# Four overlaps in a two-layer hybrid backbone: a joined opening block, recurrence operands beside the input projection, recurrence output beside the output projection, layer 1's filter beside its modulation

### What is the reference?

```python
for i in range(DEPTH):                       # DEPTH = 2
    sh1, sc1, g1, sh2, sc2, g2 = jnp.split(silu(c) @ mod_w[i] + mod_b[i], 6, axis=-1)   # modulation
    hl = rmsnorm(xl, norm1_g[i]) * (1.0 + sc1) + sh1      # the same for the context with c_ctx
    zl, zc = hl @ w_in[i], hc @ w_in[i]                   # input projection, 2688 columns
    # columns: Hyena (6 tiles of 128) | r, k, v (6) | LoRA inputs (3) | attention q, k, v (6)
    hy = hyena_mix(short_conv3(zl[hyena]), hyena_filter(...), hy_bias)     # filter from a small sine network
    rw = rwkv7_mix(...)          # operands: kk normalised per head, decay = exp(-exp(w)), a = sigmoid(..)
                                 # then the scan in both directions, a group norm, a bonus, a gate
    at = windowed_gqa(...)
    xl = xl + g1 * (concat([rmsnorm(hy), rw, rmsnorm(at)]) @ w_out[i])     # output projection
    h2 = rmsnorm(xl, norm2_g[i]) * (1.0 + sc2) + sh2
    xl = xl + g2 * peer_ffn(h2)  # per token 8 x 16 experts: rows of u and v gathered from HBM
return rmsnorm(xl, final_g)
```

### What does the change do?

- `Constants`, `Modulation(0, 0)` and the first `Norm` share one block (before: a block with the first two, all eight modulation weights buffered, then a block for the norm). Six weight buffers instead of eight. The small parameter loads move from the SP queue (two layers separately) to the GpSimd queue (both layers at once, 19 of them). TensorE waits for them ahead of the first modulation product. The loads of the norm's block (input weights, filter tables, bases, LoRA weights) follow the modulation's in the SP queue.
- `RwkvOperands` of the two mixers without expert rows run in the input projection's block, at marks 0.47 to 1.0, with results in an idle buffer. The projection takes its column groups in the order 2, 3, 4, 5, 6, 0, 1. The operands use two PSUM banks twice, so direction 1 waits for ScalarE's sigmoids of direction 0.
- `RwkvOutput` and `OutputProjection` share one block in all three places. The projection takes the inner tiles in the order 0, 1, 4, 5, 6, 7, 2, 3 and both token tiles in turn; tiles 2 and 3 wait for the recurrence's result.
- The filter spectrum of layer 1 moves from the context's projection (45 rows) to the block of `Modulation(1, 0)` (30 rows).
- The plan that divides rows of `peer_v` between PE and DVE: `(6, 6), (12, 2)` becomes `(18, 3)`, in eighths for PE.

```diff
 class Phase:
     def run(...)
-        marks = sorted(((k + 0.5) / s.steps, n) for n, s in enumerate(stages) for k in range(s.steps))
+        marks = sorted((s.span[0] + (s.span[1] - s.span[0]) * (k + 0.5) / s.steps, n) for n, s in enumerate(stages) for k in range(s.steps))
...
 class Constants(Stage):
-    steps = 1
+    steps = 2
+    span = (0.0, 0.1)
     def sync(self, sp):
-        mod.first_loads(sp)
-        sp.wait_ge(self.zeroed, 2)
-        for dst, src in self.wide:
-            sp.dma_start(dst, src).then_inc(self.rows_in, 16)
...
     def gpsimd(self, po):
+        po.wait_ge(self.zeroed, 3)
+        for dst, src in self.wide:
+            po.dma_start(dst, src).then_inc(g.params_in, 16)
     def tensor(self, pe):
...
+        yield
         pe.wait_ge(self.cond_done, 1)
-        for n in range(mod.count):
-            mod.product(pe, n)
-        pe.wait_ge(self.rows_in, 16 * len(self.wide))
+        pe.wait_ge(g.params_in, 16 * len(self.wide))
         for l in range(DEPTH):
-            pe.transpose(self.ps[:, l, 0:P], self.rows[:, l, :], g.ident[:]).then_inc(self.tp_done, 1)
+            mm = pe.transpose(self.ps[:, (1 + l) * P:(2 + l) * P], self.rows[:, l, :], g.ident[:])
+        mm.then_inc(self.tp_done, 1)
...
 class RwkvOperands(Stage):
+        if projection:
+            self.span = (0.47, 1.0)
+            self.banks = [g.rows.acc[:, n, :].rearrange("p (a c) -> p a c", a=2) for n in range(2)] * 2
+            self.kps = self.banks[0]
     def tensor(self, pe):
+        if self.projection:
+            pe.wait_ge(self.projection.evac, self.projection.cols.index(LORA0 + 1) + 1)
         for d in range(2):
+            if d and self.projection:
+                pe.wait_ge(self.sig_done, 1)
...
+        if self.projection:
+            pe.wait_ge(self.sig_done, 2)
...
 class RwkvOutput(Stage):
+    span = (0.0, 0.7)
     def sync(self, sp):
-        for k in range(0, KD, 2):
+        for k in OutputProjection.ORDER[::2]:
...
 class OutputProjection(Stage):
-    steps = 3
+    steps = 8
+    ORDER = (0, 1, 4, 5, 6, 7, 2, 3)
     def tensor(self, pe):
         broadcast_row(pe, g, self.gps, 2, 1 - self.w).then_inc(self.gate_in, 1)
-        for t in range(2):
-            for k in range(KD):
...
+        for n in range(0, KD, 2):
+            for t in range(2):
+                if t and n == 0:
+                    pe.wait_ge(self.gate_out, 1)
+                for k in self.ORDER[n:n + 2]:
+                    if t == 0:
+                        pe.wait_ge(g.w_out_in[k // 2], 16 * g.w_out_loads)
+                    if k == 2 and t == 0:
+                        pe.wait_ge(self.mixed, 1)
...
+                yield
...
 def mixers(nc, g, l, w, rows):
-    idle = [] if any(rows.values()) else [(g.rows.ring, 2)]
+    idle = [] if any(rows.values()) else [(g.rows.ring[:, HELD:, :], 2), (g.h_rows, 2)]
...
+                    if first:
+                        modulation, constants = Modulation(ph, 0, 0, 6, g.rows.acc[:, 1:2, :]), Constants(ph)
+                        norm = Norm(ph, w, 0, rows_of_h, HT, [(constants.x_in, 32), (modulation.finished, 1)])
+                        modulation.span, norm.span = (0.1, 0.7), (0.7, 1.0)
+                        ph.run(constants, modulation, norm, begin=loads)
...
+                    columns = Projection(ph, l, w, HT, weights)
+                    ph.run(columns, *([RwkvOperands(ph, l, lora, columns)] if idle else []), *([FilterSpectrum(ph, l, tables, bases)] if tables else []),
...
-            with phase(nc, g) as ph:
-                ph.run(RwkvOperands(ph, l, lora), rows=rows["operands"])
+            if not idle:
...
+                with phase(nc, g) as ph:
+                    ph.run(RwkvOperands(ph, l, lora), rows=rows["operands"])
...
-                    ph.run(RwkvOutput(ph, l, lora), rows=rows["rwkv_out"])
-                with phase(nc, g) as ph:
-                    ph.run(OutputProjection(ph, w), rows=rows["out"])
+                    recurrence = RwkvOutput(ph, l, lora)
+                    ph.run(recurrence, OutputProjection(ph, w, recurrence.mixed), rows=rows["out"])
...
 def program(nc, dram, out):
-        with phase(nc, g) as ph:
-            ph.run(Constants(ph, Modulation(ph, 0, 0, KD)))
...
-            ph.run(Modulation(ph, 1, 0, 6), rows=CONTEXT["scale"], head=5)
+            tables, bases = FilterTables(g, keep, 1), Bases(g, keep, False)
+            with phase(nc, g, [(g.S, 2)]) as ph:
+                ph.run(FilterSpectrum(ph, 1, tables, bases, own=True), Modulation(ph, 1, 0, 6), rows=CONTEXT["scale"], head=5)
...
-LATENT = dict(norm1=5, project=38, hyena=14, attend=28, operands=9, chunks=40, rwkv_out=6, out=12, norm2=5, select=87, after=8, lead=12)
+LATENT = dict(norm1=5, project=38, hyena=14, attend=28, operands=9, chunks=40, out=18, norm2=5, select=87, after=8, lead=12)
-PLAN = [(87, 7), (5, 6), (38, 4), (14, 5), (28, 5), (9, 6), (40, 5), (6, 6), (12, 2), (5, 6), (99, 7),
+PLAN = [(87, 7), (5, 6), (38, 4), (14, 5), (28, 5), (9, 6), (40, 5), (18, 3), (5, 6), (99, 7),
```

More of the change, by code:

```diff
@@ L283, in __init__ @@
         rows = self.rows
[L284 to L298, removed]
+        for name, r in sorted(ROWS.items(), key=lambda item: not item[0].startswith("hy_")):
+            src = g.dram[name]
+            if name in ("hy_b1", "hy_b2"):
+                self.wide.append((rows[r:r + 1, :, 0:64], src.rearrange("l (a n) -> a l n", a=1)))
+            elif name == "hy_freq":
+                self.wide.append((rows[r:r + 2, :, 0:64], src.rearrange("l k n -> k l n")))
+            elif name == "rw_r_k":
+                self.wide.append((rows[r:r + 2, :, :], src.rearrange("l (a h) n -> a l (h n)", h=2)))
+            elif name in ("conv_w", "rw_w0", "rw_a0"):
+                for k in range(src.shape[1]):
+                    flat = src[:, k, :].rearrange("l (a n) -> a l n", n=P)
+                    self.wide.append((rows[r + k * flat.shape[0]:r + (k + 1) * flat.shape[0], :, :], flat))
+            else:
+                flat = src.rearrange("l (a n) -> a l n", n=P)
+                self.wide.append((rows[r:r + flat.shape[0], :, :], flat))
         self.cond_rows = [(self.crow[0:KD, :], g.dram["c"].rearrange("b (a n) -> (b a) n", n=P)),
@@ L340, in tensor @@
         yield
     def vector(self, ve):
-        g, mod = self.g, self.mod
+        g = self.g
         step = chained(ve, self.v_done)
         ve.wait_ge(self.silu_done, 1)
[L346 to L352, removed]
@@ L353, in vector @@
-        ve.wait_ge(self.loaded, 16 * (2 + len(self.consts) + DEPTH))
+        ve.tensor_tensor(g.cond[:, :, 0:2], g.cond[:, :, 0:2], self.ps[:, 0:2 * KD].rearrange("p (w k) -> p k w", w=2), ALU.mult).then_inc(self.cond_done, 1)
+        yield
+        ve.wait_ge(self.tp_done, 2)
+        step(ve.tensor_copy(g.par[:], self.ps[:, P:3 * P].rearrange("p (l n) -> p l n", l=DEPTH)))
+        a = ROWS["rw_k_a"]
+        step(ve.tensor_scalar(g.omka[:], g.par[:, :, a:a + 2], -1.0, 1.0, ALU.mult, ALU.add))
@@ L459, in scalar @@
     def scalar(self, ac):
+        if self.after:
+            ac.wait_ge(*self.after[0])
         for t in range(2):
@@ L512, with __init__ @@
     CW, WB = 3, 2
-    def __init__(self, g, keep, l, w):
+    def __init__(self, g, keep, l, w, first=0):
         self.g, self.l = g, l
-        self.cols = list(range(IN_TILES)) if w or l < DEPTH - 1 else [*range(6, Q0), K0, V0]
-        self.groups = sorted({j // self.CW for j in self.cols})
+        cols = list(range(IN_TILES)) if w or l < DEPTH - 1 else [*range(6, Q0), K0, V0]
+        self.groups = sorted({j // self.CW for j in cols}, key=lambda n: (n < first, n))
+        self.cols = [j for n in self.groups for j in cols if j // self.CW == n]
         self.tile = keep("w_in_ring", [P, self.WB, KD, self.CW * P])
@@ L531, in rest @@
         for m in range(self.WB, len(self.groups)):
-            dma.wait_ge(mm_done, sum(j // self.CW <= self.groups[m - self.WB] for j in self.cols))
+            dma.wait_ge(mm_done, sum(j // self.CW in self.groups[:m - self.WB + 1] for j in self.cols))
             self.load(dma, m)
@@ L660, in __init__, with sync @@
             "spectrum_done", "arg_ready", "root_done", "eps_done")
+    def sync(self, sp):
+        if self.own:
+            self.tables.begin(sp)
+            self.bases.begin(sp)
     def layer(self, k):
@@ L1055, with __init__ @@
     steps = 6
-    def __init__(self, ph, l, weights):
+    def __init__(self, ph, l, weights, projection=None):
         g = self.g = ph.g
-        self.l = l
+        self.l, self.projection = l, projection
         sb = ph.sb
+        if projection:
+            self.span = (0.47, 1.0)
         self.wup, self.aup = weights.wup, weights.aup
         self.sq, self.lw, self.keep = sb("kk_sq", [P, 2, SEQ]), sb("log_decay", [P, 2, 2, SEQ]), sb("chunk_keep", [P, SEQ])
-        self.kps, self.ps = ph.psum("kk_ps", [P, 2, SEQ]), ph.psum("rwkv_ps", [P, 8, SEQ])
+        if projection:
```

(79 more changed lines are left out.)

108 lines of the change are left out of this document (57 added, 51 removed).

### What did one profiled run look like?

One profiled execution on the slowest core, in us unless ns is written; L12 is line 12 of the kernel. 1 busy time (PEld: TensorE's weight loads), 2 busy tenths in 40 slices (PEclk: granted clock), 3 DMA queues, 4 the chain that ended last, 5 costly groups with the idle time before them and its releaser, 6 DMA issues. The chain is left out here.

```text
span 3169.5 us, 35915 instructions
## 1 busy us (share of the span) xinstructions
PE 2338.1 (74%) x12623; PEld 1294.5 (41%) x12623; DVE 2041.1 (64%) x4534; ACT 615.6 (19%) x1464; POOL 1706.2 (54%) x1559
## 2 busy tenths in 40 slices
PE   6958876688769878866668698479588766666766
PEld 3736552255336535422125354137375422222222
DVE  2354399866787856897457776432653998556654
ACT  1332111121332211211011221012321211101011
POOL 0000067767666754777667777510001677777775
PEclk9969889999889989988779899689698888888899
DMA  6224399999897987999989989963013999999998
GB/s 229 92 89 167 105 346 363 362 401 404 316 331 274 371 305 281 364 361 357 405 337 399 351 324 362 399 244 108 1 56 104 347 359 358 392 409 407 409 408 339
DMA packets 296653, 953.52 MB, mean 301 GB/s; under 512 B 28469, under 2 KB 87067, under 8 KB 289949
## 3 DMA queue, kind: packets, MB, share of 16 engines
q0 software_dynamic: 221184, 805.40, 67.0%
q1 hardware_dynamic: 73596, 143.15, 12.6%
q10 hardware_dynamic: 1696, 2.67, 0.2%
HBM read 950.07 MB, written 1.05 MB: 300 GB/s over the span
## 5 line engine op out<-in xcount | busy, mean ns | idle before, releaser
L1895 PE MATMUL expert_sum<-expert_rows,diag 128*128 128x512 f32 x2240 | 1225.8, 684 | 512.3 <-DMA expert_rows<-in_peer_v,experts 453.7
L1869 POOL DMA_INDIRECT expert_rows<-in_peer_u,experts x768 | 858.6, 1118 | 742.5 <-DVE experts L1743 388.8
L1869 POOL DMA_INDIRECT expert_rows<-in_peer_v,experts x768 | 841.2, 1095 | 321.2 <-issue 202.2
L1895 PEld LDWEIGHTS expert_sum<-expert_rows,diag 128*128 128x128 f32 x2240 | 440.2, 212 | 1179.4 <-DMA expert_rows<-in_peer_v,experts 732.6
L1940 DVE CUSTOM_DVE_ANT_0 expert_rows<-expert_rows,H 128x1024 f32<-128x1024 f32 x512 | 617.1, 1223 | 219.0 <-DMA expert_rows<-in_peer_u,experts 193.7
L1940 DVE CUSTOM_DVE_ANT_0 expert_rows<-expert_rows,mix 128x1024 f32<-128x1024 f32 x256 | 308.6, 1224 | 120.0 <-DMA expert_rows<-in_peer_u,experts 95.7
L1960 DVE SCALAR_TENSOR_TENSOR side_sum<-expert_rows,weight,side_sum 128x1024 f32<-128x1024 f32 x202 | 259.6, 1285 | 72.1 <-DMA expert_rows<-in_peer_v,experts 69.4
L1914 ACT ACTIVATE diag<-ident,weight 128x128 f32<-128x128 f32 x560 | 193.5, 391 | 442.9 <-DVE weight L1946 184.0
L573 PE MATMUL z_ps<-HT,w_in_ring 128*128 128x256 f32 x1184 | 268.6, 385 | 9.9 <-PEq L218 6.6
L573 PEld LDWEIGHTS z_ps<-HT,w_in_ring 128*128 128x128 f32 x1184 | 228.7, 194 | 59.9 <-issue 23.1
L1617 PE MATMUL query_ps<-HT,S 128*128 128x256 f32 x768 | 190.0, 407 | 42.2 <-DMA S<-in_peer_wq 34.1
(11 more groups left out here) (517 smaller groups left out, 2645.2 us busy)
## 6 DMA issues: line engine op xcount, KB each, us to landing
w_in_ring<-in_w_in SPq DMA_DIRECT2D x25, 1536.0 KB, 10.4
mod_w<-in_mod_w SPq DMA_DIRECT2D x32, 1024.0 KB, 11.8
S<-in_peer_wq SPq DMA_DIRECT2D x24, 1024.0 KB, 13.0
expert_rows<-in_mod_w SPq DMA_DIRECT2D x16, 1024.0 KB, 5.1
w_out<-in_w_out SPq DMA_DIRECT2D x12, 1024.0 KB, 9.2
expert_rows<-in_peer_u,experts POOLq DMA_INDIRECT x768, 6.6
expert_rows<-in_peer_v,experts POOLq DMA_INDIRECT x768, 6.6
dft<-in_k_dft SPq DMA_DIRECT2D x3, 1024.0 KB, 10.2
```

Source lines behind the costliest of these rows:

```text
L1869: po.indirect_dma_start(out=self.ring[:, r.n % RING, :], out_offset=None, in_=g.tables[r.table], in_offset=bass.IndirectOffsetOnAxis(ap=se ...
L1895: mm = pe.matmul(self.acc[:, j, :], self.diag[:, v.rank % DIAGS, :], self.ring[:, v.n % RING, j * BANK:(j + 1) * BANK], start=first, stop= ...
```

### How fast was the old version?

| what | value |
|---|---|
| time, median of 3 runs | 3178.51 us (3169.68 to 3182.46) |
| the profiled execution | 3171.58 us, span 3169.5 us |
| busy in the span | PE 74%, DVE 64%, POOL 54%, ACT 19% |
| GpSimd's gather of one row of `peer_u` | 1118 ns each, 768 of them |
| last 256x128 matmul of the input projection, context of layer 0 | ends 140.5 us |
| operands phase, layer 0 context and layer 1 latent tokens | near 188 to 211 and near 2257 to 2281 us |
| output phases of layer 0 context | near 309 to 357 us |
| DMA busy share, 480 to 2080 us | 0.86 to 1.00 in eight stretches of 180 to 220 us |

### What did the forecast say?

DMA was taken to bound the gathers, dependent work on PE, ACT and DVE the opening and the mixers without expert rows. Savings of 34 + 14 + 3 + 2 = 53 us gave 3125 us, between 3095 and 3152.

### Did it help?

The edit saved 1.5% of the run time.

The changed kernel takes 3131.88 us (median of 4 runs, 3125.79 to 3143.16), the kernel before 3180.49 us on the same chip (median of 4). The ratio is 0.9847, 95% interval 0.9820 to 0.9873: 48.6 us, or 1.5%, faster.

The account below looks back on a forecast made before the run.

Parts of the forecast that it names:

- Operands: Two mixers without expert rows: operands beside the PE-bound projection; each layer loses 23 us, gains about 7; 34 us together.
- the blocks' ends: Part of the 34 us for the operands: 2 us saved at the ends of the phases.
- Output stages: Merged recurrence output and projection: PE starts near 314 us; 6 us in each of two places, 2 with gathers.
- Opening: Norm overlaps the first products; some 8 us could go, but 19 GpSimd loads hold PE; 3 us kept.
- Moved filter: Layer 1's filter spectrum, moved to the block of `Modulation(1, 0)`, gives 2 us.
- Gathers: Between 480 and 2080 us gathers hold the DMA engines near full, so almost nothing is gained there.
- The way to a slower end: Projections stretched 30 us each, opening 5 us later, DVE 15 us behind gathers: 3194 us; slower had chance 0.02.

### Why was the prediction right, and where its terms were off?

The forecast was 3125 us (3095 to 3152), a gain of 53 us; measured were 3131.88 us and 48.6. The main cause of the gain is that the recurrence's operands run beside the input projection in the two mixers that have no gathers. With that part alone undone the kernel took 3162.64 us, 30.8 more. Joining the output stages gives most of the rest: with both undone it took 3180.57 us, level with the kernel before (3179.72 us in the same series).

- Operands, forecast 34 us. From the start of layer 0's projection to the recurrence's output the traces give 255.1 and 240.0 us; in layer 1, from the norm on, 257.7 and 244.3. That is 28.4 us, so this is the term that was oversized. Its base was right: a block of 22.7 us goes twice, and the projection grows by about 7 us (6.6 and 8.3). That leaves 30.5 us; the other 2 us were lost in small parts in the norm of layer 1 and in the stages between projection and output. What the growth is made of was wrong. The forecast had 4 us of matmuls and 3 us in which PE sits out ScalarE's sigmoids. The trace shows 4.7 us of matmuls and no such wait, since whole columns of projection, 3.6 us each, stand between the parts of the operands. The rest is 1.5 us at the end, where the column order now puts convolution columns (PE idle 2.31 us instead of 0.78, with the operands in the block or without), and in layer 1 some 2 us beyond that: in its first 7 us the granted clock was 0.65 instead of 1.00, and PE started 21 matmuls instead of 30. That does not go with the operands: with only the output stages apart they ran in the same place and the clock there was 1.00, with operands and output stages both apart it was 0.72. Why it differs from one execution to the next stays open. The 2 us put down for the blocks' ends were not found.
- Output stages, forecast 6 us in each of two places and 2 among the gathers. The blocks fell from 48.2 to 42.0, from 48.0 to 41.7 and from 66.4 to 62.6 us. With the stages apart again but the new order of loads kept they lasted 49.5, 47.6 and 68.6 us, and PE was idle for 8.3 us in front of the projection. The mechanism was right, and the size too in the two places; among the gathers the block gave 3.8 us for the 2 forecast, and none of it could be followed to the end.
- Opening, forecast 3 us; the input projection starts 3.9 us earlier. The reasoning held in direction: 19 small loads hold back the products. But its working was off in ways that cancelled, and that the end of the last product came out (38.3 us for "past 38") is luck. The forecast had the loads land near 25 us because GpSimd takes 1.1 us for each. GpSimd issued one in 0.56 us and was done at 13.1 us, yet the last landed only at 22.9, while the DMA engines were busy for 0.90 of those 22.9 us with weights and tokens. The forecast then had six late products at 1.9 us each. They took 1.2 us each, in 7.4 us, and the last two products waited for their weights, whose loads could go out only when buffers came free at 25.5 us. With PE's wait for the small loads moved behind the sixth product, these two loads went out from 9.1 us on and the last product ended at 33.4 us; but the tokens, on another queue, landed 4.4 us later (35.7 against 31.4). The Trainium skill, "DMA: Bandwidth & Descriptors", "Issuing engines are not separate DMA queues", says that transfers started from different engines end up interleaved on the same 16 DMA engines, and only issue time is saved. The trace agrees: the issues ended at 13.1 us and the last load landed at 22.9, and weights sent earlier on one queue delayed tokens on another. That the other transfers made the small loads late was not tested by itself.
- Moved filter, forecast 2 us. In the traces its new block got 6.6 us longer (99.5 to 106.1) and the context's norm and projection of layer 1 8.2 us shorter (168.7 to 160.5). Net 1.6 us, in a stretch whose sum did not fall.
- Gathers, forecast "almost nothing". The stretch from the first feed-forward to layer 1's latent tokens took 1749.7 us before and 1755.3 after, and between 1743.6 and 1755.3 in six kernels, one execution each. So no gain inside it can be told. With the output stages apart the kernel entered the stretch 5.7 us behind the changed kernel (337.9 against 332.2 us), was 11.8 us behind where the second norm of layer 0's latent tokens starts (1132.3 against 1120.6) and level with it where layer 1's latent tokens start (2087.3 against 2087.5). This one trace made up what it had lost inside the stretch and what it had lost ahead of it as well. That time saved ahead of the gathers reaches the end is therefore read from the medians: with the operands apart, 30.6 us more in the dependent stretches made the kernel 30.8 us slower.
- The way to a slower end, projections stretched by 30 us each, did not come: PE was busy 91.6 of 94 us in one and 80.0 of 82 in the other.

The traces account for 36.6 us of the medians' 48.6. The dependent stretches gave 44.7, and the one profiled execution of the changed kernel lost 8.2 in gathers against the profiled one of before. The last gather stretch, which none of the kernels changes, scatters by more than that (747 to 772 us), so the difference between the two sums is put down to single executions; that was not tested further.

### What carries over to other kernels?

A block bound by dependent latency (here PE at the lower clock, DVE busy 15 of 23 us) goes well beside one that is bound by PE. Call the long block the host and the stage moved into it the guest. Price the move by the PE time that the host takes on (here 4.7 us for a block of 22.7), and look at what the host's last column leaves for the barrier (here 1.5 us). Where an engine runs its work in order, put a full unit of the host's work between two dependent steps of the guest: with columns of 3.6 us in between, no wait was left here. Ask of each saving whether it lies ahead of a stretch that a transfer stream fills or inside it. Ahead of it, the saving arrived here in the medians (30.8 us of 30.6); inside it, none could be told from a scatter of 12 us.

### What did the runs show of the hardware that had not been expected?

- The granted clock at the start of the chunks (the recurrence's scan) stayed low when the idle block ahead was gone. With the operands block in front of them (PE busy 7.6 of 22.7 us) the first 15 us ran at 0.50, and without it they ran at 0.50 too. These are windows of their first 15 us, before (layer 1) and after (layers 0 and 1):

```profile
2281.00:2296.00 15.00, 7.88 (x89) 6.16 (x90) 7.90 (x25) 1.32 (x4) 0.00 (x0) 0.50 0.00 0
191.00:206.00 15.00, 7.71 (x80) 5.51 (x80) 7.71 (x25) 1.31 (x4) 0.35 (x2) 0.50 0.87 325
2248.00:2263.00 15.00, 7.35 (x86) 5.95 (x88) 7.48 (x24) 1.25 (x4) 0.00 (x0) 0.50 0.01 2
```

PE is busy for half of these windows, in short bursts that wait for DVE. PE was not busy ahead of them either: its idle time before the first matmul of the chunks fell from 17.7 to 10.5 us in layer 0 and from 17.6 to 10.4 in layer 1. What a chunk stage right behind a busy PE would be granted is not shown.

- The 19 small loads, 0.08 MB in all by the page of DMA queues for the first 50 us, were issued by 13.1 us, and the last landed 9.8 us later among megabyte loads. Their size said nothing on when they would be there.
- The stretch of 512 gathers at the end is the same program in the changed kernel and in the one with the output stages apart, and took 749.7 us in one and 772.3 in the other, with the DMA engines busy for 0.97 and 0.95 of the time. A difference of 10 us in the total needs many runs in this kernel.
